# Four w_ada slabs of the gMLP's stage used between the heads of attention

### What is the reference?

```python
def modulation(cvec, w_ada, b_ada):                # six vectors of 2048 for each kind of token
    m = (jax.nn.silu(cvec) @ w_ada + b_ada)[..., None, :]
    return jnp.split(m, N_MOD, axis=-1)            # sh1, sc1, g1, sh2, sc2, g2

def latent_layer(x, mods, k_ctx, v_ctx, P):
    sh1, sc1, g1, sh2, sc2, g2 = mods
    h = rms_norm(x, P['n_mix_pre']) * (1 + sc1) + sh1
    q, k, v, u, vb, ga, gb = in_projection(h, P)                      # h @ w_in
    o_a = neighbourhood_attention(q, k, v, k_ctx, v_ctx, P['rpb'])    # 8 heads of 128
    o_b = spatial_gating(gelu(u), gelu(vb), P['ln_v'], P['w_s'], P['b_s'])   # the gMLP's stage
    m = sigmoid(ga) * (o_a @ P['w_pa']) + sigmoid(gb) * (o_b @ P['w_pb'])
    x = x + g1 * rms_norm(m @ P['w_o'], P['n_mix_post'])
    return ffn_residual(x, sh2, sc2, g2, P)
```

### What was edited?

The list of slabs changes: a w_ada slab stands behind the bias block of each odd head (1, 3, 5, 7), and one is left behind the fourth w_in slab of the gMLP's stage, in place of one after attention and one after each w_in slab. TensorE uses them after the odd heads, into bank 7, which attention doesn't use, and turns them into columns in bank 7 too, at the fourth key tile of the unit that follows; VectorE's copy and its additions move likewise. The order of the w_ada slabs among themselves is the same, as are their number and all arithmetic.

```diff
@@ -217,7 +217,7 @@
         ADA_LATER = [(m, s) for m in (2, 4, 3, 5) for s in range(4)]
         ADA_NO = {ms: i for i, ms in enumerate(ADA_FIRST + ADA_LATER)}
         later = iter(ADA_LATER)
-        QKV_ADA, G_ADA, M_ADA = {0: [], 512: []}, {}, {}
+        QKV_ADA, ATT_ADA, M_ADA = {0: [], 512: []}, {}, {}
 
 
         for ms in ADA_FIRST[:6]:
@@ -234,12 +234,13 @@
         slab_ada(*QKV_ADA[2560][1])
         for h in range(NH):
             slab(("bias", h), (biasT_d[h], 0, 6, 512))
-        AFTER_ATT = next(later)
-        slab_ada(*AFTER_ATT)
+            if h % 2 == 1:
+                ATT_ADA[h] = next(later)
+                slab_ada(*ATT_ADA[h])
         for c0 in (4096, 4608, 3072, 3584):
             slab_in(c0)
-            G_ADA[c0] = next(later)
-            slab_ada(*G_ADA[c0])
+        G_ADA = next(later)
+        slab_ada(*G_ADA)
         for cq in range(4):
             slab_in(5120 + cq * 512)
             if cq <= 2:
@@ -498,11 +499,11 @@
 
             small = []
 
-            def ada(m, s):
+            def ada(m, s, bk=0):
 
                 n = ADA_NO[(m, s)]
                 w, = slab_in_use(("ada", m, s))
-                ps = bank(0, "dve", "ada", n)
+                ps = bank(bk, "dve", "ada", n)
 
                 for r in range(4):
                     for q in range(4):
@@ -512,11 +513,11 @@
                 slab_done(("ada", m, s))
                 small.append(n)
 
-            def ada_small():
+            def ada_small(bk=1):
                 while small:
                     n = small.pop(0)
                     pe.wait_ge("dve", "ada", n)
-                    ps = bank(1, "dve", "adaT", n)
+                    ps = bank(bk, "dve", "adaT", n)
                     for j in range(4):
                         mm = T.matmul(ps[:, 2 * j:2 * j + 2], lhsT=rtile[:, j * 128:(j + 1) * 128], rhs=sel,
                                       start=True, stop=True)
@@ -685,12 +686,15 @@
                     mm.then_inc(*tick("pe", "S", n_))
                     if behind:
                         pv(*behind)
+                    if i == 3:
+                        ada_small(7)
                     behind = (u, i, n_, q, va, i == len(kts) - 1)
                 pv(*behind)
                 if q0 == 512:
                     slab_done(("bias", h))
-
-            ada(*AFTER_ATT)
+                    if h in ATT_ADA:
+                        ada(*ATT_ADA[h], 7)
+
             allb = list(range(8))
             for si, c0 in enumerate((4096, 4608)):
                 w, = slab_in_use(("win", c0))
@@ -699,7 +703,6 @@
                     mm_group(ps[:, :], lambda k: hT[:, k, t * 128:(t + 1) * 128], lambda k: w[:, k, :], 16, "gv", si, t)
                     ada_small()
                 slab_done(("win", c0))
-                ada(*G_ADA[c0])
             for si, c0 in enumerate((3072, 3584)):
                 w, = slab_in_use(("win", c0))
                 for j in range(4):
@@ -709,7 +712,7 @@
                                  lambda k: hT[:, k, tb * 512:(tb + 1) * 512], 16, "gu", si * 4 + j, tb)
                         ada_small()
                 slab_done(("win", c0))
-                ada(*G_ADA[c0])
+            ada(*G_ADA)
             ada_small()
             pe.wait_ge("ws", "in")
             for t in range(8):
@@ -1021,12 +1024,18 @@
             V.tensor_copy(out=identb, in_=identf).then_inc(*tick("dve", "identb"))
 
             def ada(m, s):
-                n = ADA_NO[(m, s)]
+                ada_copy(ADA_NO[(m, s)])
+                ada_columns(m, s)
+
+            def ada_copy(n):
                 dve.wait_ge("pe", "ada", n)
                 V.tensor_copy(out=rtile, in_=banks[BK[("ada", n)]][:, :]).then_inc(*tick("dve", "ada", n))
+
+            def ada_columns(m, s):
+                n = ADA_NO[(m, s)]
                 dve.wait_ge("pe", "adaT", n)
                 for v in range(2):
-                    src = banks[1][:, 0:8].rearrange("p (j v) -> p j v", v=2)[:, :, v]
+                    src = banks[BK[("adaT", n)]][:, 0:8].rearrange("p (j v) -> p j v", v=2)[:, :, v]
                     V.tensor_tensor(out=MODS[:, m, 4 * s:4 * s + 4, v], in0=src, in1=b_adaT[:, m, 4 * s:4 * s + 4],
                                     op=ALU.add).then_inc(*tick("dve", "mods", n, v))
                 mark("dve", "adaT", n)
@@ -1166,8 +1175,12 @@
                 dve.wait_ge("dve", "rc", u)
                 V.tensor_tensor(out=qT[:, h, q0:q0 + q], in0=banks[3 + u % 2][:, 0:q], in1=rc[u % 2][:, 0:q],
                                 op=ALU.mult).then_inc(*tick("dve", "oa", u))
-
-            ada(*AFTER_ATT)
+                if q0 == 512 and h in ATT_ADA:
+                    ada_copy(ADA_NO[ATT_ADA[h]])
+                if q0 == 512 and h - 1 in ATT_ADA:
+                    ada_columns(*ATT_ADA[h - 1])
+            ada_columns(*ATT_ADA[7])
+
             n_ = 0
             for si, c0 in enumerate((4096, 4608)):
                 for t in range(8):
@@ -1203,8 +1215,7 @@
                             dve.wait_ge("dve", "gc", t, hf)
                             V.tensor_tensor(out=GV[:, t, hf * 512:(hf + 1) * 512], in0=tmp[i], in1=LNG[:, hf * 512:(hf + 1) * 512],
                                             op=ALU.mult).then_inc(*tick("dve", "gn", t, hf))
-            for c0 in (3072, 3584):
-                ada(*G_ADA[c0])
+            ada(*G_ADA)
             n_ = 0
             for t in range(8):
                 for gh in range(2):
```

### Where does the old version spend its time?

How to read it: one execution, slowest core, us unless ns; L and a number is a source line. 1 busy time by engine, 2 the same in 40 slices (tenths; PEclk the granted TensorE clock), 3 DMA queues, 4 the chain that set the end, 5 groups by cost and what they waited for, 6 DMA issues and landing times.

```text
span 2125.5 us, 22177 instructions; the slowest of 8 cores (2094.0 to 2125.5 us)
## 1 busy us (share of the span) xinstructions
PE 1880.3 (88%) x8955; PEld 878.6 (41%) x9124; DVE 453.7 (21%) x748; ACT 339.5 (16%) x683; POOL 142.2 (7%) x145
## 2 busy tenths in 40 slices
PE   0547999786998998999699999999999999999994
PEld 0423554322444444444255444444444444444441
DVE  0421220632234122121255201110110110001113
ACT  2301111253321000111044200000000000001100
POOL 1000000000000000000101000000000000000000
PEclk9868999698999999999899999999999999999997
DMA  9999489439895777775944956666666654556498
GB/s 227 151 154 187 70 127 155 65 67 133 125 141 77 108 115 120 126 119 100 187 149 127 132 72 74 74 75 73 73 78 80 80 67 75 87 87 119 69 186 252
DMA packets 236692, 243.53 MB, mean 115 GB/s; under 512 B 3696, under 2 KB 224432, under 8 KB 231984
## 3 DMA queue, kind: packets, MB, share of 16 engines
q0 software_dynamic: 224944, 188.49, 64.7%
q1 hardware_dynamic: 10496, 45.22, 6.4%
q10 hardware_dynamic: 1152, 8.39, 1.0%
HBM read 409.57 MB, written 21.00 MB: 203 GB/s over the span
## 4 chain that ended last, share of the span: by engine, by line
PE 77%; DMA 16%; DVE 2%; issue 2%; another core or an unknown queue 2%; ACT 1%; POOL 0%; DVEq 0%; ACTq 0%; POOLq 0%
PE bank L528 53%; PE bank L808 13%; DMA big<-w_in 8%; DMA big<-w_ada 4%; PE bank L529 4%; DMA big<-w_down 2%; DMA big<-w_o 1%; PE bank L582 1%; DVE big L1165 1%; PE bank L670 1%; PE bank L509 1%; PE bank L521 1%; PE bank L671 1%; PE bank L766 1%
## 5 line engine op out<-in xcount | busy, mean ns | idle before, releaser
L528 PE MATMUL bank<-big 128*128 128x512 bf16 x5686 | 1315.9, 381 | 58.8 <-DMA big<-w_in 27.5
L528 PEld LDWEIGHTS bank<-big 128*128 128x128 bf16 x5818 | 571.9, 99 | 739.8 <-issue 88.3
L808 PE MATMUL bank<-big 128*128 128x512 bf16 x1380 | 307.3, 383 | 23.3 <-DMA big<-w_down 20.6
L808 PEld LDWEIGHTS bank<-big 128*128 128x128 bf16 x1408 | 138.4, 98 | 192.2 <-issue 29.3
L1314 DVE TENSOR_TENSOR big<-bank,big 128x512 bf16<-128x512 f32 x88 | 60.8, 691 | 542.1 <-PE bank L529 537.4
L529 PE MATMUL bank<-big 128*128 128x512 bf16 x422 | 159.1, 377 | 0.9
L1002 ACT ACTIVATE big<-bank 128x512 f32<-128x512 f32 x88 | 52.5, 597 | 543.6 <-PE bank L529 543.5
L509 PE MATMUL bank<-big 128*32 128x512 bf16 x384 | 31.1, 453 | 100.5 <-DMA big<-w_ada 100.5
L1026 DVE COPY big<-bank 128x512 f32<-128x512 f32 x24 | 16.6, 690 | 345.3 <-PE bank L509 344.9
L957 ACT ACTIVATE big<-bank 128x512 bf16<-128x512 f32 x64 | 38.2, 597 | 309.7 <-PE bank L529 309.7
L1324 DVE TENSOR_TENSOR big<-bank,big 128x512 f32<-128x512 f32 x32 | 22.1, 691 | 244.3 <-ACT big L1009 244.3
(11 more groups left out here) (128 smaller groups left out, 826.2 us busy)
## 6 DMA issues: line engine op xcount, KB each, us to landing
big<-w_ada POOLq DMA_DIRECT2D x24, 2048.0 KB, 31.0
big<-w_in POOLq DMA_DIRECT2D x18, 2048.0 KB, 27.5
big<-w_down POOLq DMA_DIRECT2D x20, 1408.0 KB, 12.3
big<-w_gate POOLq DMA_DIRECT2D x22, 1024.0 KB, 10.9
big<-w_up POOLq DMA_DIRECT2D x22, 1024.0 KB, 16.9
big<-xin SPq DMA_DIRECT2D x2, 4096.0 KB, 32.2
big<-xin SPq DMA_DIRECT2D x8, 1024.0 KB, 5.7
x1s<-big ACTq DMA_DIRECT2D x8, 1024.0 KB, 4.3
```

The source lines that it names most:

```text
L528: T.matmul(ps, lhsT=lhs(k), rhs=rhs(k), start=(k == 0), stop=False)
L808: mm = T.matmul(ps[:, :], lhsT=actT[t // 4][:, kk * 11 + k, (t % 4) * 128:(t % 4 + 1) * 128], rhs=w[:, k, :], start=(kk == 0 and k == 0), ...
```

### How long did it take before?

| what | value |
|---|---|
| median time of 3 runs | 2121.9 us (2121.24 to 2122.29) |
| the profiled execution's own time | 2126.52 us |
| its span, slowest core | 2125.5 us (cores: 2094.0 to 2125.5) |
| PE busy | 1880.3 us (88%) |
| DVE, ACT, POOL busy | 453.7, 339.5, 142.2 us |
| chain that ended last | PE 77%, DMA 16%, DVE 2% |
| DMA: w_ada slab | 24 of 2048.0 KB, 31.0 us to landing |
| DMA: w_in slab | 18 of 2048.0 KB, 27.5 us to landing |
| DMA: bias block | 8 of 768.0 KB, 7.3 us to landing |
| PE, 16 matmuls of one w_ada slab (L509) | 1.05 us at full clock |

### Faster or slower?

About level: a run takes 0.32% more time than it did.

The changed kernel takes 2128.72 us (median of 20 runs), the kernel before 2122.83 us in the runs beside it. The ratio is 1.0032, 95% interval 1.0017 to 1.0048: about 6 to 7 us slower. The slowest core of the profiled execution spans 2131.2 us (before: 2125.5), its chain is PE 79% and DMA 14% (before: 77% and 16%).

A forecast was written before the change was run, and what follows sets the result against it. Attention was taken as bound by TensorE with the DMA half idle, the gMLP's stage as bound by the DMA. 14 us later gv plus 2.5 us gaps minus 9 us saved: about 7 us slower, 2129 us, range 2118 to 2140.

The forecast's parts named there:

- slower by over 0.2%: Whole kernel: the changed kernel takes over 0.2% longer than before; chance 0.55, against 0.3 for within 0.2%.
- 12.3 MB at 140 GB/s are 88 us, plus 2 to 3 us of gaps: End of latent head 1 to first gv matmul: these bytes must land first, so gv starts at 532 at the earliest.
- The rival in the prediction: Ahead of gv: at 169 GB/s, 12.3 MB take 73 us; 2120 us in all; faster by over 0.2% had chance 0.15.
- a slab is asked for only once its place is free: Three-place ring in attention: late requests leave gaps; with the clock falling in waits, 2 to 3 us added.
- TensorE waits between heads for w_ada, or for a bias that shares the engines with it: Latent heads: two heads take 20 us but ask for 3.7 MB, 26 us of DMA, so TensorE must wait.
- three uses of w_ada, near 2 us each, hide in this: Between latent heads: TensorE's three added uses, near 2 us each, fit inside its DMA waits.
- that saves 9 us: gMLP's stage, from first gv matmul: 121 us should become 112 us with one w_ada slab left.
- each later w_in slab takes 29.7 to 31 us at 134 to 140 GB/s, though its groups need 27.6: gMLP's stage before the change: bound by the DMA, as each w_in slab comes beside a w_ada slab.
- the stages behind keep their order and their waits: Stages after the gMLP's stage: order and waits unchanged, so no term in the sum for them.

### Why was the prediction right, and where its terms were off?

**The main cause.** The change makes the kernel 6 to 7 us slower because two more 2,048 KB slabs must pass the DMA between the latent heads, and everything queued behind them comes later: bias blocks, the next w_ada slab, and the first w_in slab, without which the gMLP's stage can't begin. In the mean of the cores the time from the end of latent head 0 to the first gv matmul (the first of the gMLP's stage) grew from 83.7 to 99.3 us, and the DMA share from the end of head 1 to there from 0.71 to 1.01. With the transfers of just those two slabs cut to a sixteenth, places, waits and matmuls kept, it was 92.3 us, and the stage's end stood 1.0 us behind that of the kernel before in place of 8.0. With TensorE's work on the slabs behind heads 1, 3 and 5 cut to one matmul each and all transfers kept, it stayed at 99.1 us.

**Where TensorE loses it.** Its wait for the first w_in slab didn't grow (11.3 us in the mean of the cores, 11.6 before); that slab is asked for at the end of head 6, and it is the heads that end later, by 14.2 us. Of these, 5.1 are new waits for w_ada and bias blocks, and 6.3 were still there with the two transfers short and are the three uses of w_ada. The rest, 2.8 us, fits the low clock behind the waits: 0.50 from 472.13 to 480.00 on the profiled core. The wait for the w_ada slab behind head 7 grew by 1.3 us more.

**The time.** 2129 us was forecast, slower by over 0.2% as the likeliest case; 2128.72 us was measured, ratio 1.0032 (1.0017 to 1.0048). That the sum hits so closely is in part luck. The first gv matmul came 0.9 us less late than forecast, the stage saved 1.3 us less, and the stages behind gave back 1 to 2 us that no term had; the first and the last offset the second.

**The step "12.3 MB at 140 GB/s are 88 us, plus 2 to 3 us of gaps".** Its result held. On the profiled core the stretch took 93.2 us at 138 GB/s, in the mean of the cores 89.4 us at 146 GB/s. gv was forecast 16.5 us later than before; the mean says 15.6. Its make-up was a little different. By the mean rate some 13.0 MB moved and not 12.3 (an estimate, 89.4 us at 146 GB/s), as the slabs behind the first w_in slab were already asked for; and for 6.5 us the DMA share was under 0.5, which the 140 GB/s and the 2 to 3 us together cover. The rival in the prediction, a DMA that carries 169 GB/s throughout, came only in parts: from 519.10 to 536.22 the profiled core had 157 to 163 GB/s, but the fullest long stretch of any run here had 151 GB/s, in the mean of the cores.

**The step "a slab is asked for only once its place is free".** It held, at about the size given. With the three w_ada slabs in a place of their own, so that bias blocks and the first w_in slab were asked for about a head sooner, gv came 2.0 us sooner. The w_ada slabs were asked for no sooner there, and 4.9 us with a share under 0.5 remained, so what the ring costs in all stays open.

**The step "TensorE waits between heads for w_ada, or for a bias that shares the engines with it".** It held: on the profiled core 5.08 us for w_ada after head 3, 2.42 us for the bias of head 4. TensorE had the bias block 18.6 us after its issue, where 7.3 us to landing was the median before. The Trainium skill, page "DMA: Bandwidth & Descriptors", section "Issuing engines are not separate DMA queues", says that all DMAs run on the same 16 engines and interleave, whoever issued them. The trace agrees in what it shows, a small block beside a large slab in flight that takes 18.6 us for 7.3; here both came from one issuing engine.

**The step "three uses of w_ada, near 2 us each, hide in this".** It held, and it was the least certain one. With 1 matmul in place of 16, and one of the four column products, attention was not shorter (99.1 for 99.3 us): the waits for w_ada and bias ahead of gv grew from 8.4 to 12.2 us in the mean of the cores. But the uses hide only beside full transfers. With two transfers shortened, gv still came 8.6 us later than before, 6.3 of it the three uses, 2.1 us each. A slab between the heads therefore has two prices here, bytes and work, and the larger one was paid.

**The step "that saves 9 us" was mis-sized.** The stage fell by 7.7 us, from 122.9 to 115.2. The estimate took 4 x 27.6 + 1.5 = 112 us, and left out that the first gv groups start at a low clock after the wait: the 15 matmuls after 10.84 us of idle take 5.95 us, where 15 take 3.40 us later on. The 121 us that it was taken from had this start in them.

**The step "each later w_in slab takes 29.7 to 31 us at 134 to 140 GB/s, though its groups need 27.6" was read too simply.** A DMA share near 1 was taken as the whole reason, though TensorE was busy for 29.20 of the 29.70 us of the last slab. TensorE's own floor was 29.5 us a slab, 27.6 of groups and 1.9 of w_ada work: with three transfers shortened the stage still took 120.9 us. With the work cut and the transfers kept it took 123.0 us, with a longer wait and slower matmuls in its place. Both limits stood within 2 us of each other. The change lowers both at once, and that fits a saving in the stage far larger than either part alone.

**The step "the stages behind keep their order and their waits" was not exact.** The stage's end stands 8.0 us later, the kernel's end 6 to 7 us. The stretch from the first to the last w_in slab of the merging stage took the slower core of each pair 252.9 us before and 250.0 us now, in the mean; the section on the hardware below tells of it.

**What stays open.** That a slab fetched ahead of the latent heads is worth moving is seen in the traces (the variant with slabs behind heads 1 and 7 alone: 0.3 us more to gv, 2.9 us less in the stage), but its time, ratio 1.0001 (0.9984 to 1.0018), doesn't show it. Nor did any run ask for the w_ada slabs sooner, or shorten transfers and work together.

### What carries over to other kernels?

Before moving a transfer into a stretch where the DMA looks half idle, add up the bytes that must land between the last event that frees a place and the first use behind the stretch, and divide by the rate of a stretch whose share is near 1; here 88 us of transfers against the 74 us that the stretch had taken gave the answer. Idle DMA time can have a deadline behind it: filling it here delayed what was queued next, up to the slab that starts the following stage. And where a stage has a DMA share near 1 and an engine that is nearly always busy, two limits may be close together: cutting one alone then brings little (2.0 and -0.1 us here, 7.7 for both), and the two shares don't tell which one holds.

### What did the runs show of the hardware?

In every pair of neighbouring cores (0 and 1, 2 and 3, and so on) one is some 20 us slower, and it is the one that comes later to the merging stage. From the first to the last w_in slab issued there, core 4 of the kernel before took 254.2 us and core 5 234.4 us; core 5 had begun 3.2 us earlier. The waits of core 4 in that stage are for w_in:

```profile
PE bank L528 <- DMA big<-w_in: 12.3, 5, 3.7
```

Core 5 has 1.2 us of them. From 685 to 940 us core 4 moved 113 GB/s and core 5 124. It was so in all 32 pairs of the eight kernels profiled: the earlier core took 233 to 236 us, the later one 244 to 256 us. The later core's time shrinks with the lag: core 4 of the changed kernel, 9.6 us behind its neighbour, took 247.1 us, and the two largest lags, 14.1 and 14.9 us, gave 243.8 and 244.0 us. With whatever lag they came (1.9 to 14.9 us), the two cores issued the last w_in slab there 20 to 25 us apart. A delay of the later core alone is thus largely taken up in this stage, which fits the 1 to 2 us that the kernel gets back behind the gMLP's stage; no run tried it. The Trainium skill, page "HBM Reference", section "Specifications (TRN2)", says that the two cores of a pair share the bandwidth of one HBM domain. The trace fits that, but no run here took the neighbour away, so the cause of the unequal times wasn't tried.
